# A backbone layer on eight cores: two forward gates moved into the first phase, the value product with its operands swapped, three adaLN groups on TensorE

## The chip, the cores and the metric

The kernel runs on the 8 cores of one Trainium2 chip, each core with the same program and its own data. No core talks to another. The metric is the time on the device of the slowest core, in microseconds (us), median over the runs.

## What is computed

One layer of a diffusion backbone over 512 latent tokens and 256 context tokens, width 2048, all in float32. What matters of the reference:

```python
sh1, sc1, g1, sh2, sc2, g2 = split(silu(c) @ w_ada + b_ada, 6)      # adaLN, also for c_ctx
h = rms_norm(x) * (1 + sc1) + sh1                                   # latent and context tokens
u, v, q, i, ff, fb, g = split(h @ w_in)                             # 7 blocks of 1024 columns
a = gelu(u) * (w_s @ rms_norm(gelu(v)) + b_s)                       # gMLP heads
f = lb + (1 - lb) * sigmoid(ff or fb)                               # gates of 8 recurrent heads
o = forward scan + backward scan of (q, 1 - f, i, log f)            # context first, then latent
y = rms_norm(o) * silu(g)
x = x + g1 * (concat(a, y) @ w_out)
h = rms_norm(x) * (1 + sc2) + sh2
x = x + g2 * (relu(h @ w_ff1) ** 2 @ w_ff2)
return rms_norm(x)
```

Heads 0 to 3 scan in raster order, heads 4 to 7 column by column.

## The kernel before

Each core computes the 64 output tokens of its own grid row, but needs the gates of all 768 tokens for every head, since the decays of the whole sequence stand between a key and its query. The weights come in **units** of 128 x 1024 float32 (512 KB), one DMA each, issued by SyncE (`load_unit`, L445). Units up to `U_VALUES` are numbered by `stream_order()`; the numbers set the order on TensorE, on ScalarE (`tasks`) and of the DMAs, and `STEP_AT` and `ADA_PLAN` hang steps of the recurrence on places (unit, eighth of it). There are four stages.

**First phase.** TensorE computes the first third of the adaLN product (64 tiles `ada1_w`, `ada1_quad`, L1202, four contraction tiles k to a quad), whose columns are cut in chunks (`CHUNKS`, four of 4 token tiles kt). When a chunk's quads are done, VectorE copies the row (L796), TensorE turns it into columns (`ada1_pick`, L1208), VectorE adds bias and gain (L800, L802) and scales the tokens of the chunk (L812), ScalarE adds the shift and rounds to the high part `h_hi` (L554), VectorE forms the low part `h_lo` (L817). `pair_tile` (L1231 to L1233) then multiplies the tile kt by the gate weights of heads 0 and 1: three matmuls (high x high, high x low, low x high) for each block of 128 columns and each part of the tokens, 512 columns wide for a forward gate, 512 and 256 for a backward gate. The gate weights are split too, by ScalarE (`hi`, L547) and GpSimd (L515). `pe.wait_ge(in_lo, 2 * kt + 2)` makes TensorE wait for a tile's tokens.

**Second phase** (units 8 to 135). Three kinds of unit alternate: `own` units (q, v, g, u for the core's own rows, 8 units for each half; `own_pair` L1257, and L1357 for v), `ada` units (second part of adaLN on TensorE, five groups of 8, `ada2_units` L1295) and `gate` units of heads 2 to 7 (L1379 to L1381; 4 per head, 8 tiles kt each). Into them the steps of the recurrence are placed: for every head six levels and a first one, each a small product on TensorE (`scores`, L1285 for raster heads, L1283 for column heads) between VectorE's `meet`, `grow` and `merge` (L973 to L1040), then `far_scores` (L1332). VectorE computes the rest of adaLN meanwhile, 44 columns of 128 in 88 halves (`ada(key)`, L839, as many at each key as `ADA_PLAN` says; tiles `ada_w`, three slots, loaded at L455). The ring of units has six slots.

**Values.** For both groups g of four heads and each kt, `mix_tokens` (L1430 to L1432) multiplies tokens by scores, ScalarE keeps the result (`p_sb`, L642) and `take_values` (L1444) multiplies the value weights by it, four products of 128 x 128 weights by 64 columns. In the first pass the tokens are turned too (`turn_tokens`, L1414), and head 7's steps run. The slots that `mix_tokens` of the second pass frees, from its fourth tile on (`wait_slot`, `mixed_tokens` 20, 24, 28, 32), take units of the last stage.

**Output and MLP.** 32 + 128 + 128 units through `own_pair` (L1257), a ring of 42 slots.

Of the kernel before, what the change touches and what calls it, by code (L numbers as in the profile page):

```python
# [22 lines left out]
ACT = mybir.ActivationFunctionType  # L23
# [22 lines left out]
CHUNKS = (4, 4, 4, 4)  # L46
# [18 lines left out]
ADA_COLUMNS, ADA_GROUPS = 44, 5  # L65
UNITS_AMONG_ADA1 = {15: (0, 1), 31: (2, 3), 47: (4, 5), 63: (6, 7)}
# [13 lines left out]

def stream_order():

    own = [("own", n, i) for n in range(len(OWN_GROUPS)) for i in range(8)]
    ada = [("ada", c, i) for c in range(ADA_GROUPS) for i in range(8)]
    order = [("pair", i) for i in range(8)] + own[:8]
    own = own[8:]
    for h in range(2, HEADS):
        places = iter([("gate", h, d, half) for d in range(2) for half in range(2)])
        pattern = "oooogoooogoooogoooog" if h == 2 else "aaaagaoaagaogoogoooo" if h == HEADS - 1 else "aaaagaoaagaooogoooog"
        for what in pattern:  # L90
            order.append(next(places) if what == "g" else own.pop(0) if what == "o" else ada.pop(0))
    assert not own and not ada
    return order
# [29 lines left out]
_f = [gate_at(2, 0, 0), gate_at(2, 0, 1)]  # L123
_b = [gate_at(2, 1, 0), gate_at(2, 1, 1)]
STEP_AT[0] = [(_f[0], 2), (_f[0], 4), (_f[0], 6), (_f[1], 0), (_f[1], 2), (_f[1], 4), (_f[1], 5), (_f[1], 7)]
STEP_AT[1] = [(_b[0], 3), (_b[0], 5), (_b[0], 7), (_b[1], 1), (_b[1], 3), (_b[1], 5), (_b[1], 7), (gate_at(3, 0, 0), 2)]
for _h in range(2, HEADS - 1):
    _b = [gate_at(_h + 1, 1, 0), gate_at(_h + 1, 1, 1)]
    STEP_AT[_h] = [(_b[0], 1), (_b[0], 3), (_b[0], 5), (_b[0], 7), (_b[1], 1), (_b[1], 3), (_b[1], 5)]
    STEP_AT[_h].append((gate_at(_h + 2, 0, 0), 2) if _h < HEADS - 2 else (gate_at(7, 1, 1) + 2, 0))  # L130
# [6 lines left out]
for _h in range(HEADS):  # L137
    _at = STEP_AT[_h]
    _before, _prep, _level, _end = {
        0: (8, 1, (1, 1, 1, 1, 1, 1, 1), 1), 1: (0, 2, (1, 1, 1, 1, 1, 1, 1), 1),  # L140
        7: (3, 2, (2, 2, 2, 2, 2, 2, 2), 4)}.get(_h, (2, 1, (0, 1, 0, 1, 0, 1, 0), 0))
# [9 lines left out]
for _m in range(1, len(ADA_UNIT)):  # L151
    ADA_UNIT[_m] = max(ADA_UNIT[_m], ADA_UNIT[_m - 1])
assert len(ADA_UNIT) == 2 * ADA_COLUMNS, len(ADA_UNIT)

def ring1_place(u):

    return u if u < 8 else u - EARLY
# [1499 lines left out]
```

## Time and profile before

| | us |
|---|---|
| median of 3 runs (range) | 1120.09 (1118.09 to 1122.15) |
| the profiled execution, whole | 1124.37 |
| its span, slowest core (6) | 1122.6 |
| spans of the 8 cores | 1100.2 to 1122.6 |
| busy: TensorE / weight loads | 941.6 / 547.2 |
| busy: VectorE / ScalarE / GpSimd | 404.8 / 201.4 / 110.4 |
| DMA | 321.85 MB, 287 GB/s in the mean |

Busy time is the time in which an engine has an instruction in work, and a busy share over the span is a mean over stages that have different limits. The granted clock is TensorE's: 1.00 is 2.4 GHz, 0.50 is 1.2 GHz. The table of the page cuts the span into 40 slices; the stretches of the next section are cut where the stages meet: the first phase ends at 170.4 us, the second at 558.9, the values at 690.

### The profile page before, as it was taken

What the parts mean: (1) busy time and instruction counts of PE and PEld (TensorE: products, weight loads), DVE (VectorE), ACT (ScalarE), POOL (GpSimd) and SP (SyncE); (2) the same over time, 40 slices, a digit from 0 to 9 for tenths busy, and PEclk for the clock granted to TensorE, in tenths of its full rate; (3) what the DMA queues carried; (4) which work ended last, traced back from release to release, by engine and by line L of the source; (5) the groups of instructions that cost most, each with busy time, mean ns of one, the idle gap of its engine ahead of it and who ended that gap; (6) DMA issues with size and microseconds to landing.
All of it is one profiled execution on the core that took longest, in us unless ns stands there. A gap on an engine that the chain in (4) does not pass through costs nothing.

```text
span 1122.6 us, 12924 instructions; the slowest of 8 cores (1100.2 to 1122.6 us)
## 1 busy us (share of the span) xinstructions
PE 941.6 (84%) x5140; PEld 547.2 (49%) x5140; DVE 404.8 (36%) x1064; ACT 201.4 (18%) x337; POOL 110.4 (10%) x68
## 2 busy tenths in 40 slices
PE   0689988899999999898989999999777776767675
PEld 0145563557577777676789997433222121212121
DVE  4454475565647383848478511110000000000001
ACT  5322233111122222122153311101000000000000
POOL 0013341010312122112000000000000000000000
PEclk9989988997899999998999999989999999999999
DMA  9999979988777887768358989999999999999996
GB/s 284 337 326 338 327 251 292 287 253 247 244 243 244 242 247 217 240 197 294 121 168 284 314 279 316 337 333 326 343 328 329 339 329 331 335 329 336 329 329 224
DMA packets 89101, 321.85 MB, mean 287 GB/s; under 512 B 11728, under 2 KB 11856, under 8 KB 88272
## 3 DMA queue, kind: packets, MB, share of 16 engines
q1 hardware_dynamic: 89040, 321.01, 88.1%
q8 instruction: 41, 0.67, 0.2%
q14 instruction: 20, 0.16, 0.0%
HBM read 320.45 MB, written 0.52 MB: 286 GB/s over the span
## 4 chain that ended last, share of the span: by engine, by line
DMA 38%; PE 35%; DVE 2%; SPq 2%; POOL 1%; ACT 1%; issue 1%; DVEq 0%
DMA ring<-in_w_stream 30%; PE bank L1257 8%; DMA raw<-in_w_gates 7%; PE bank L1379 5%; PE bank L1380 4%; PE bank L1381 4%; PE bank L1444 2%; PE bank L1283 2%; PE bank L1430 2%; PE bank L1431 2%; PE bank L1432 2%; DMA ada_w<-in_w_adat 1%; PE bank L1414 1%; SPq L445 1%; POOL lo L515 1%; PE bank L1474 1%
## 5 line engine op out<-in xcount | busy, mean ns | idle before, releaser
L1257 PE MATMUL bank<-ring,hid 128*64 128x512 f32 x512 | 136.1, 616 | 55.1 <-DMA ring<-in_w_stream 54.1
L1257 PE MATMUL bank<-ring,xs 128*64 128x512 f32 x512 | 130.1, 621 | 31.7 <-DMA ring<-in_w_stream 28.1
L515 POOL TENSOR_TENSOR lo<-raw,hi 128x512 fp32r<-128x512 f32 x64 | 110.2, 1743 | 424.0 <-ACT hi L547 424.0
L839 DVE SCALAR_TENSOR_TENSOR ada_w<-ada_w,c_row 128x1024 f32<-128x1024 f32 x88 | 111.0, 1269 | 112.9 <-DMA ada_w<-in_w_adat 112.8
L1379 PE MATMUL bank<-hl,hi 128*128 128x512 f32 x352 | 134.2, 381 | 18.5 <-POOL lo L515 18.5
L1380 PE MATMUL bank<-hl,hi 128*128 128x512 f32 x352 | 125.4, 356 | 0.0
L1381 PE MATMUL bank<-hl,lo 128*128 128x512 f32 x352 | 124.9, 355 | 0.0
L1257 PEld LDWEIGHTS bank<-ring,hid 128*64 128x64 f32 x512 | 26.0, 135 | 159.5 <-DMA ring<-in_w_stream 156.8
L1202 PE MATMUL bank<-ada_w,cs_wide 128*32 128x512 f32 x256 | 55.8, 645 | 43.8 <-DMA ada_w<-in_w_ada 43.5
L1379 PEld LDWEIGHTS bank<-hl,hi 128*128 128x128 f32 x352 | 69.3, 197 | 43.5 <-POOL lo L515 26.5
L1257 PEld LDWEIGHTS bank<-ring,xs 128*64 128x64 f32 x512 | 31.1, 138 | 117.7 <-DMA ring<-in_w_stream 88.4
L547 ACT ACTIVATE hi<-raw 128x1024 fp32r<-128x1024 f32 x32 | 33.8, 1057 | 291.8 <-DMA raw<-in_w_gates 291.8
L1380 PEld LDWEIGHTS bank<-hl,hi 128*128 128x128 f32 x352 | 70.0, 199 | 8.6 <-issue 0.2
L1381 PEld LDWEIGHTS bank<-hl,lo 128*128 128x128 f32 x352 | 69.7, 198 | 9.4
L1138 DVE SCALAR_TENSOR_TENSOR x<-bank,mod,x 128x64 f32<-128x64 f32 x16 | 3.4, 278 | 192.1 <-PE bank L1474 192.1
L1148 DVE TENSOR_TENSOR hid<-squares 128x256 f32<-128x256 f32 x16 | 6.8, 426 | 179.3 <-ACT squares L670 179.3
L663 ACT ACTIVATE turn_in<-bank 128x512 f32<-128x512 f32 x24 | 14.3, 597 | 285.2 <-PE bank L1257 285.2
L1430 PE MATMUL bank<-s_hi,hl 128*128 128x256 f32 x192 | 57.0, 297 | 0.0
L1432 PE MATMUL bank<-s_hi,hl 128*128 128x256 f32 x192 | 54.2, 282 | 0.0
L1431 PE MATMUL bank<-s_lo,hl 128*128 128x256 f32 x192 | 54.2, 282 | 0.0
L1202 PEld LDWEIGHTS bank<-ada_w,cs_wide 128*32 128x32 f32 x256 | 9.1, 111 | 79.5 <-issue 40.0
L1257 PE MATMUL bank<-raw,chunk 128*64 128x512 f32 x168 | 40.8, 611 | 0.9 <-DMA raw<-in_w_stream 0.7
(193 smaller groups left out, 1212.3 us busy)
## 6 DMA issues: line engine op xcount, KB each, us to landing
ring<-in_w_stream SPq DMA_DIRECT2D x288, 512.0 KB, 18.9
raw<-in_w_stream SPq DMA_DIRECT2D x114, 512.0 KB, 7.6
ada_w<-in_w_adat SPq DMA_DIRECT2D x88, 512.0 KB, 7.0
ada_w<-in_w_ada SPq DMA_DIRECT2D x64, 512.0 KB, 10.2
raw<-in_w_gates SPq DMA_DIRECT2D x32, 512.0 KB, 10.8
x_all<-in_xt SPq DMA_DIRECT2D x4, 1536.0 KB, 16.3
early<-in_w_stream SPq DMA_DIRECT2D x6, 512.0 KB, 12.1
chunk<-in_chunk_t SPq DMA_DIRECT2D x1, 1024.0 KB, 25.6
```

Source lines behind the costliest of these rows:

```text
L515: pool.tensor_tensor(lo_of(u)[:, half], raw_of(u)[:, half], hi_of(u)[:, half].bitcast(F32), ALU.subtract).then_inc(lo_done, 1)
L547: act.activation(hi_of(u), raw_of(u), ACT.Copy).then_inc(hi_done, 1)
L839: dve.scalar_tensor_tensor(w, w, 1.0, c_row[:, half], ALU.mult, ALU.mult, accum_out=sums[:, n:n + 1]).then_inc(ada_summed, 1)
L1202: mm = pe.matmul(B_ADA_ROWS[32 * a:32 * a + 32, 0:wide], cs_wide[:, k], ada1_w[n % ADA1_SLOTS][:, at:at + wide], start=(k < 2), stop=(k >= ...
L1257: mm = pe.matmul(dst[half * OWN:(half + 1) * OWN, :], src[:, 2 * i + half, 0:OWN], raw_of(u)[:, half * HALF:(half + 1) * HALF], start=firs ...
L1283: mm = pe.matmul(B_SCORE[:, b * OWN:(b + 1) * OWN], k[:, b * P:(b + 1) * P], q, start=True, stop=True)
L1379: pe.matmul(dst, wh, h_hi[:, kt, t], start=(kt == 0), stop=False)
L1380: pe.matmul(dst, wh, h_lo[:, kt, t], start=False, stop=False)
L1381: mm = pe.matmul(dst, wl, h_hi[:, kt, t], start=False, stop=(kt == KT - 1))
L1430: pe.matmul(dst, hh, s_hi[:, g, b], start=(b == 0), stop=False)
L1431: pe.matmul(dst, hh, s_lo[:, g, b], start=False, stop=False)
L1432: mm = pe.matmul(dst, hlow, s_hi[:, g, b], start=False, stop=(b == 5))
```

## The change

- `CHUNKS` is eight chunks of 2 tiles instead of four of 4. The `ada1` matmuls are 256 columns wide instead of 512 and twice as many. Row and columns of a chunk share one bank (`B_ADA1`), so the next chunk's first quad waits for the bias add of the one before.
- The first phase computes six blocks per kt instead of four: `PAIR_BLOCKS` adds the forward gates of heads 2 and 3. It has 12 units instead of 8. The backward context parts of heads 0 and 1 share a bank. Inside a kt the order is: blocks 0 and 1, the quads of the next chunk, blocks 2 and 3, the pick (odd kt), blocks 4 and 5.
- The second phase loses four gate units and two `ada` groups (ADA_GROUPS 5 to 3): 108 units instead of 128. `ADA_COLUMNS` is 52 instead of 44: VectorE has 104 halves instead of 88. `BETWEEN` says which units stand between gates, `STEP_AT` and `ADA_PLAN` are new.
- `take_values` has the kept product as the stationary operand (128 x 64) and the weights as the moving one (128 columns); two heads write the two halves of the output partitions. The result is then copied (`out_keep`) and turned (`turn_out`, two transposes per group).

```diff
-CHUNKS = (4, 4, 4, 4)
+CHUNKS = (2,) * 8
-ADA_COLUMNS, ADA_GROUPS = 44, 5
-UNITS_AMONG_ADA1 = {15: (0, 1), 31: (2, 3), 47: (4, 5), 63: (6, 7)}
+ADA_COLUMNS, ADA_GROUPS = 52, 3
+PAIR_BLOCKS = ((0, 0), (0, 1), (1, 0), (1, 1), (2, 0), (3, 0))
+PAIR_UNITS = KT * len(PAIR_BLOCKS) // 8
+BETWEEN = ("aaaa", "aaaa", "oooo", "oooo", "aaaa", "aaaa", "oooo", "oooo", "ooo", "aaa", "aaa", "aao", "oooo", "ooo", "ooo", "oo", "oo", "oooooo")
...
+    for between in ("ooooo", "ooooo", "oooooo") + BETWEEN:
+        order += [next(own) if what == "o" else next(ada) for what in between]
+        order += [gate for gate in (next(gates, None),) if gate]
...
+STEP_AT[0] = [(_b2[0], 5), (_b2[0], 7)] + [(_b2[0] + i, 0) for i in (1, 2, 3, 4, 5)] + [(_b2[1], 2)]
+STEP_AT[1] = [(_b2[1] + i, 0) for i in (3, 4, 5, 6)] + [(_b3[0], 1), (_b3[0], 3), (_b3[0], 5), (_b3[0], 7)]
...
-        7: (3, 2, (2, 2, 2, 2, 2, 2, 2), 4)}.get(_h, (2, 1, (0, 1, 0, 1, 0, 1, 0), 0))
+        (8, 0, (0, 1, 1, 1, 1, 1, 1), 1), (0, 1, (1, 1, 1, 1, 0, 1, 1), 1), (0, 1, (0, 1, 1, 1, 1, 1, 1), 0), (1, 1, (1, 1, 1, 1, 1, 1, 1), 0),
+        (0, 4, (1, 1, 1, 1, 1, 1, 1), 0), (0, 3, (0, 1, 1, 1, 1, 1, 1), 0), (0, 4, (1, 1, 1, 1, 1, 1, 1), 0), (2, 2, (2, 2, 2, 2, 2, 2, 2), 4))[_h]
...
             def ada1_quad(j, i):
                 if i == 0 and j:
-                    pe.wait_ge(ada1_rows, j)
+                    pe.wait_ge(mod1_ready, 2 * j - 1)
...
             for kt in range(KT):
-                j, u = max(j for j in range(len(CHUNKS)) if CHUNK_AT[j] <= kt), kt // 2
-                done, n = kt - CHUNK_AT[j], CHUNKS[j]
-                if j + 1 < len(CHUNKS):
-                    for i in range(4 * done // n, 4 * (done + 1) // n):
-                        ada1_quad(j + 1, i)
+                j = kt // 2
                 if kt == 0:
                     pe.wait_ge(root, 1)
                 pe.wait_ge(in_lo, 2 * kt + 2)
-                wait_unit(u)
-                pair_tile(u, kt, (0,))
-                if j + 1 < len(CHUNKS) and done == n - 1:
+                pair_tile(kt, (0, 1))
+                if j + 1 < len(CHUNKS):
+                    for i in range(2 * (kt % 2), 2 * (kt % 2) + 2):
+                        ada1_quad(j + 1, i)
+                pair_tile(kt, (2, 3))
+                if j + 1 < len(CHUNKS) and kt % 2:
                     ada1_pick(j + 1)
-                mm = pair_tile(u, kt, (1,))
+                pair_tile(kt, (4, 5))
...
                 for c in range(4):
+                    rows_, cols = slice(c % 2 * OWN, (c % 2 + 1) * OWN), slice(c // 2 * P, (c // 2 + 1) * P)
                     w = raw_of(u)[:, kt % 2 * HALF + c * P:kt % 2 * HALF + (c + 1) * P]
-                    mm = pe.matmul(O_BANKS[g][:, c * OWN:(c + 1) * OWN], w, p_sb[:, n % 2, c * OWN:(c + 1) * OWN], start=(kt == 0 and c == 0), stop=(kt == KT - 1), skip_group_check=True)
+                    mm = pe.matmul(O_BANKS[g][rows_, cols], p_sb[:, n % 2, c * OWN:(c + 1) * OWN], w, start=(kt == 0 and c < 2), stop=(kt == KT - 1), skip_group_check=True)
...
+            def turn_out(g):
+                pe.wait_ge(o_taken, g + 1)
+                for c in range(2):
+                    mm = pe.transpose(O_TURNED[g][:, c * P:(c + 1) * P], o_in[:, g, c * P:(c + 1) * P], IDENT)
+                mm.then_inc(o_turned, 1)
```

Three places of the order say what moved. The first is TensorE in the first phase, where one chunk ends and the next begins (`hl` are the tokens, `hi1` and `lo1` the split gate weights; `in_lo` counts low parts of tokens). Before, the pick, head 1's blocks, then the quads of the chunk after, and only then the block that waits for the new tokens:

```order
L1208 MATMUL bank3<-const_49,ada1_row_75 128x4 x3
L1231 MATMUL bank2<-hl_62,hi1_61 128x512 [waits lo_done]
L1232 MATMUL bank2<-hl_62,hi1_61 128x512
L1233 MATMUL bank2<-hl_62,lo1_159 128x512
L1231 MATMUL bank7<-hl_62,hi1_61 128x512
L1232 MATMUL bank7<-hl_62,hi1_61 128x512
L1233 MATMUL bank7<-hl_62,lo1_159 128x512
L1231 MATMUL bank5<-hl_62,hi1_61 128x256
L1232 MATMUL bank5<-hl_62,hi1_61 128x256
L1233 MATMUL bank5<-hl_62,lo1_159 128x256
L1202 MATMUL bank6<-ada1_w0_66,cs_wide_74 32x512 [waits ada1_landed0,ada1_rows]
```

and now the pick, six matmuls of blocks 4 and 5, and at once the block that waits for the new tokens (`in_lo`):

```order
L1253 MATMUL bank6<-const_49,ada1_row_75 128x4 [waits ada1_rows]
L1253 MATMUL bank6<-const_49,ada1_row_75 128x4
L1282 MATMUL bank0<-hl_62,hi1_61 128x512
L1283 MATMUL bank0<-hl_62,hi1_61 128x512
L1284 MATMUL bank0<-hl_62,lo1_160 128x512
L1282 MATMUL bank2<-hl_62,hi1_61 128x512
L1283 MATMUL bank2<-hl_62,hi1_61 128x512
L1284 MATMUL bank2<-hl_62,lo1_160 128x512
L1282 MATMUL bank3<-hl_62,hi1_61 128x512 [waits lo_done,in_lo]
L1283 MATMUL bank3<-hl_62,hi1_61 128x512
L1284 MATMUL bank3<-hl_62,lo1_160 128x512
```

The quads of the next chunk now come behind that block. Before there were three such places, now there are seven.

The second is TensorE in the second phase, at head 0's levels (`q_meet`, `k_meet`; `chunk` are the core's own tokens). Before, two tiles of a gate, or four own units, stood between two levels:

```order
L1285 MATMUL bank5<-q_meet_99,k_meet_98 64x64 [waits scores_merged,level_ready]
L1379 MATMUL bank0<-hl_62,hi1_61 128x512
L1380 MATMUL bank0<-hl_62,hi1_61 128x512
L1381 MATMUL bank0<-hl_62,lo1_159 128x512
```

and now there is one own unit between two of them:

```order
L1333 MATMUL bank5<-q_meet_99,k_meet_98 64x64 [waits scores_merged,level_ready,raw_landed2]
L1405 MATMUL bank3<-raw1_60,chunk_64 128x512 x2
L1333 MATMUL bank5<-q_meet_99,k_meet_98 64x64 [waits scores_merged,level_ready,raw_landed3]
L1405 MATMUL bank3<-raw1_60,chunk_64 128x512 x2
L1333 MATMUL bank5<-q_meet_99,k_meet_98 64x64 [waits scores_merged,level_ready,raw_landed4]
L1405 MATMUL bank3<-raw1_60,chunk_64 128x512 x2
```

What is behind a level on TensorE waits for VectorE there.

The third is VectorE at the last levels of a column head. Before, every second level had an adaLN half (L839) in it:

```order
L1006 TENSOR_TENSOR tot<-tot 128x2x2
L1010 TENSOR_TENSOR keys<-keys,tot 128x16x16 x2
L1016 TENSOR_TENSOR kq<-kq,tot 128x2x16 x2
L1040 COPY_PREDICATED score<-mask,bank 128x256
L973 COPY q_meet<-kq 128x32 x2
```

and now every level has one (L884):

```order
L1051 TENSOR_TENSOR tot<-tot 128x2x2
L1055 TENSOR_TENSOR keys<-keys,tot 128x16x16 x2
L1061 TENSOR_TENSOR kq<-kq,tot 128x2x16 x2
L1085 COPY_PREDICATED score<-mask,bank 128x256
L884 SCALAR_TENSOR_TENSOR ada_w,mod_52<-ada_w,c_row 128x1024
L1018 COPY q_meet<-kq 128x32 x2
```

The half stands between the merge of a level and the copies that the next one but one needs.

## Rows read from the trace of the kernel before

**Rows 1.** Stages: us; PE, PEld, DVE, ACT, POOL busy (count); clock, DMA share, GB/s.

```profile
68.30:146.00 77.70, 75.22 (x395) 41.94 (x396) 29.62 (x59) 18.61 (x35) 19.91 (x8) 1.00 1.00 329
146.00:170.40 24.40, 20.90 (x96) 17.50 (x97) 20.21 (x34) 8.23 (x15) 12.10 (x4) 0.83 0.73 230
170.40:558.90 388.50, 362.17 (x2052) 258.53 (x2052) 230.90 (x694) 78.34 (x113) 72.61 (x48) 0.94 0.77 240
...
652.00:1122.60 470.60, 368.46 (x1737) 136.06 (x1736) 27.47 (x77) 31.77 (x67) 0.00 (x0) 0.98 0.98 324
```

**Rows 2.** The chain that ended last, where its bound changes: start, us, what.

```profile
762.51 20.64 DMA ring<-in_w_stream
```

**Rows 3.** Value product and last sums, cores 5, then 6: ns, first to last start.

```profile
L1444 PE MATMUL bank<-p_sb,raw x256: 221/275/275, 551.5 to 668.5; 128*128 128x64 f32 x128
...
L1480 PE MATMUL bank<-squares,const x64: 275/275/476, 702.5 to 1095.1; 128*128 128x64 f32 x64
...
L1444 PE MATMUL bank<-p_sb,raw x256: 221/275/275, 570.5 to 690.1; 128*128 128x64 f32 x128
...
L1480 PE MATMUL bank<-squares,const x64: 275/275/323, 725.5 to 1117.5; 128*128 128x64 f32 x64
```

**Rows 4.** Timeline, last chunk of the first phase: start, us, instruction, [idle].

```profile
146.64 0.95 PE L1208 MATMUL bank<-const,ada_row 128*128 128x4 f32 x8
...
147.84 1.22 DVE L802 TENSOR_TENSOR mod<-mod,const 128x8 f32<-128x8 f32 x1
...
152.94 0.80 PE L1231 MATMUL bank<-hl,hi 128*128 128x512 f32 x1 [3.50 <-DVE hl L817]
```

**Rows 5.** Timeline of PE, the chunk border at 89.3 us: the waiting block.

```profile
96.93 0.50 PE L1231 MATMUL bank<-hl,hi 128*128 128x512 f32 x1
```

**Rows 6.** Timeline of PE, first pick and first tiles kt.

```profile
59.21 1.16 PE L1208 MATMUL bank<-const,ada_row 128*128 128x4 f32 x8 [0.86 <-DVE ada_row L796]
...
68.38 0.47 PE L1231 MATMUL bank<-hl,hi 128*128 128x512 f32 x1
...
71.12 0.39 PE L1232 MATMUL bank<-hl,hi 128*128 128x512 f32 x1
71.35 0.39 PE L1233 MATMUL bank<-hl,lo 128*128 128x512 f32 x1
...
72.02 2.51 PE L1202 MATMUL bank<-ada_w,cs_wide 128*32 128x512 f32 x16
```

**Rows 7.** Two stretches behind waits of TensorE (columns as in rows 1).

```profile
152.90:159.50 6.60, 6.56 (x19) 5.39 (x20) 6.60 (x13) 4.78 (x8) 5.86 (x1) 0.54 0.43 157
456.00:463.00 7.00, 7.00 (x34) 6.08 (x33) 6.76 (x15) 1.06 (x1) 1.91 (x3) 0.76 0.68 238
```

**Rows 8.** Timeline of PE: v units, ada units, own units.

```profile
201.65 7.06 PE L1357 MATMUL bank<-raw,chunk 128*128 128x512 f32 x16
...
405.27 0.64 PE L1295 MATMUL bank<-raw,cs_row 128*32 128x256 f32 x8
...
421.19 3.65 PE L1257 MATMUL bank<-raw,chunk 128*64 128x512 f32 x16
```

**Rows 9.** Waits of TensorE, 170.4 to 590 us: in total, times, longest.

```profile
PE bank L1379 <- POOL lo L515: 18.5, 8, 3.5
```

**Rows 10.** VectorE, merges with one adaLN half between: raster, then column head.

```profile
199.56 0.21 DVE L1040 COPY_PREDICATED score<-mask,bank 64x64 f32<-64x64 uint8 x1
...
201.87 0.21 DVE L1040 COPY_PREDICATED score<-mask,bank 64x64 f32<-64x64 uint8 x1
...
413.87 0.44 DVE L1040 COPY_PREDICATED score<-mask,bank 128x256 f32<-128x256 uint8 x1
...
417.07 0.44 DVE L1040 COPY_PREDICATED score<-mask,bank 128x256 f32<-128x256 uint8 x1
```

**Rows 11.** The chain, two turns of the second pass over the values.

```profile
655.15 0.84 PE bank L1444 x8
658.20 0.84 PE bank L1444 x8
```

More of the change, by code:

```diff
@@ L78 @@
 TURNED = [n for n, (kind, _) in enumerate(OWN_GROUPS) if kind != "v"]
+BETWEEN = ("aaaa", "aaaa", "oooo", "oooo", "aaaa", "aaaa", "oooo", "oooo", "ooo", "aaa", "aaa", "aao", "oooo", "ooo", "ooo", "oo", "oo", "oooooo")
 def stream_order():
[L83 to L92, printed above, removed]
+    own = iter([("own", n, i) for n in range(len(OWN_GROUPS)) for i in range(8)])
+    ada = iter([("ada", c, i) for c in range(ADA_GROUPS) for i in range(8)])
+    gates = iter([("gate", h, d, half) for h in range(2, HEADS) for d in ((0, 1) if h >= RASTER_HEADS else (1,)) for half in range(2)])
+    order = [("pair", i) for i in range(PAIR_UNITS)] + [next(own) for _ in range(8)]
+    for between in ("ooooo", "ooooo", "oooooo") + BETWEEN:
+        order += [next(own) if what == "o" else next(ada) for what in between]
+        order += [gate for gate in (next(gates, None),) if gate]
+    assert next(own, None) is None and next(ada, None) is None and next(gates, None) is None
     return order
@@ L153, with group_step, next_gate @@
 assert len(ADA_UNIT) == 2 * ADA_COLUMNS, len(ADA_UNIT)
+def group_step(c):
+    end = UNIT_AT["ada", c, 7]
+    h = min(h for h in STEP_AT if STEP_AT[h][1][0] > end)
+    return h, min(i for i in range(1, STEPS) if STEP_AT[h][i][0] > end)
+ADA_STEP = {group_step(c): c for c in range(ADA_GROUPS)}
+assert all(i <= 3 for _, i in ADA_STEP)
+def next_gate(n):
+    return min((u for u in GATE_OF if u > own_end(n)), default=None)
 def ring1_place(u):
[L158 removed]
+    return u if u < PAIR_UNITS else u - EARLY
 def ring1_unit(place):
[L162 removed]
+    return place if place < PAIR_UNITS else place + EARLY
 RING2 = [("hi", i) for i in range(HI1)] + [("keys", i) for i in range(2)] + [("ada", i) for i in range(5)]
@@ L558, in _ @@
             for kt in range(KT):
-                if kt % 2 == 0 and kt >= 4:
-                    hi(kt // 2)
+                for u in range(2, PAIR_UNITS):
+                    if kt == (8 * u + 8) // len(PAIR_BLOCKS) - 1:
+                        hi(u)
                 tokens_hi(kt)
@@ new lines, in pair_tile @@
+                    c = slice(place * P, (place + 1) * P)
+                    wh, wl = hi_of(u)[:, c], lo_of(u)[:, c]
+                    for dst, t in parts:
+                        start = first and (j != 3 or t.start == CTX)
+                        pe.matmul(dst, wh, h_hi[:, kt, t], start=start, stop=False, skip_group_check=True)
+                        pe.matmul(dst, wh, h_lo[:, kt, t], start=False, stop=False, skip_group_check=True)
+                        mm = pe.matmul(dst, wl, h_hi[:, kt, t], start=False, stop=last, skip_group_check=True)
```

196 lines of the change are left out of this document (107 added, 89 removed).

## Prediction

> **What bounds the kernel now.** I read the stages first, since no share of the whole span says anything here. [Rows 1] show four of them. From 68.3 to 146 us both bounds meet: TensorE is busy for 75.2 of 77.7 us at a granted clock of 1.00 (2.4 GHz), and the DMA share is 1.00 too. From 146 to 170.4 us the DMA has done its part of the first phase, and TensorE works alone at 0.83. In the second phase the DMA share is 0.77 and TensorE is busy for 362 of 388.5 us at 0.94, so it sets the time. From 652 us on the DMA share is 0.98 to the end, and the chain of waits [rows 2] is a chain of DMA pieces from 762.5 us on.
>
> That last stage has a fixed length. In [rows 3] core 5 starts its last value product at 668.5 us and its last sum at 1095.1, core 6 at 690.1 and 1117.5: 426.6 and 427.4 us apart, though one is 22 us ahead of the other. So what the first three stages lose or gain reaches the end one to one, and the question is how long they get.
>
> **First phase.** The change gives it 2 x 16 forward blocks more and cuts the adaLN columns in eight chunks. The order shows what this does to the border of two chunks. The new chunk's tokens can only be made behind the pick. In [rows 4] the pick ends at 147.59 us (146.64 + 0.95) and the first block that needs the tokens starts at 152.94: 5.35 us for VectorE, ScalarE and VectorE again, and behind head 1's blocks TensorE sat idle for 3.50 of them. This is the border at which before had no quad left to put in between. At the others a quad stood there, and [rows 5] have no idle time ahead of the block at all. Now no border has one: behind the pick come blocks 4 and 5 alone, and the quads of the next chunk stand behind the waiting block. Seven borders wait.
>
> Now the pace. Matmuls of 512 columns start 0.23 us apart [rows 6]; a forward block of three costs 0.70 us, a backward one with its 256 wide part 1.05. A kt has four forward and two backward blocks, 4.9 us, a chunk of two 9.8. A quad of the old kind, four tiles, takes 2.51 us [rows 6]; eight tiles 5.0. (The `ada` units, which have the new width of 256, take 0.56 us for a tile [rows 8], which would make 4.5. I take the row of the same operands.) The pick has half the columns of 0.95 us: 0.5. The wait is 5.35 - 1.4 of blocks 4 and 5 = 3.95 us.
>
> Behind a wait the clock is low. After the 3.5 us of rows 4 TensorE ran for 6.6 us at 0.54, mostly 1.2 GHz, which loses 3.0 us; another wait was followed by 7.0 us at 0.76, 1.7 us lost [rows 7]. I take 2.0, nearer the second, since the new borders are like the first but a part of the low stretch may fall in the wait. A chunk then takes 9.8 + 5.0 + 0.5 + 3.95 + 2.0 = 21.25 us, more than its eight tiles and one and a half units need from the DMA (9.5 x 1.59 = 15.1 us: 512 KB at the 329 GB/s of rows 1), so the DMA no longer sets any of it.
>
 By that rule, were each border's slow stretch as long as the first of rows 7, the seven would lose 21 us instead of 14, and the sum below would be 7 us higher; the two stretches of rows 7 differ, so I stay between them.
>
> The start comes earlier: the first pick is at 59.21 us and needs 16 tiles; 8 tiles less are 12.7 us, 46.5. From it to the first block is 9.17 us [rows 6], so 55.7. Seven chunk periods are 148.8, the last chunk has no quads, 9.8. End: 214.3 us instead of 170.4, **+44**. From below: wait 2.9 (L802 took 1.22 us in rows 4 and may take a fifth of it), quads 4.5, no clock lost, start 52.8: 186, +16. From above: 23.6 us a chunk with 3.3 of clock: 231, +61.
>
> **Second phase.** Removed from TensorE: the same 32 forward tiles, 32 x 0.70 = 22.4 us, and 16 `ada` units of 0.56 = 9.0 [rows 8]. TensorE waited 18.5 us in eight places for a gate unit's low parts [rows 9]; with 20 gate units instead of 24 I take 3 off. Added to VectorE are 16 halves of 1.2 us. Where they bind: a raster level with a half in it takes 2.31 us from merge to merge [rows 10]. TensorE now has one v unit and the 0.3 us level between two levels of heads 0 and 1, 7.06 / 4 + 0.3 = 2.07 us [rows 8], at seven places: +1.7 us. The column levels take 3.20 us [rows 10] against two tiles kt and a score, 2.1 + 0.84: at most 0.3 short, which the own units between the two halves of a gate cover; 0. Should that cover go, 4 heads x 6 x 0.3 = 7 us. The DMA has 34 loads (20 units, 14 adaLN halves) around head 4's gates, 54 us at 1.59, where TensorE has as much work: +2. Sum: -22.4 - 9.0 - 3 + 1.7 + 2 = **-31**; bounds -45 (all of rows 9 goes with the work) and -15. SyncE's queue is the same but for the numbers; GpSimd and ScalarE have as many units to split as before.
>
> **Values.** In the second pass a turn is 3.05 us, 0.84 of it the value product [rows 11]. The nearest row for the new form is an own unit, two products of 64 output rows side by side, 512 columns wide, in 0.91 us [rows 8]: 128 columns are 0.23, two such pairs 0.45. Each turn is 0.39 us shorter. Only those up to the fourth tile of the second pass count, since there the slots for the DMA-bound stage come free: 20 x 0.39 = 7.8, less 0.8 for the two transposes and their copy: **-7**. Bounds: 0 if the pairs run one after the other, -12.5 for all 32. The four adaLN halves more at the end lie beside it.
>
> **Sum.** +44 - 31 - 7 = +6 us on the profiled execution's 1124.4 (span 1122.6): 1130.4. That execution was 4.3 above the median of 1120.1, so the forecast is **1126**.
>
> **The rivals.**
> - *The clock holds at the borders* (0.13). For it: the waits are short, and the dense stretch of rows 1 ran at 1.00. Against it: both of rows 7. 14 us less: 1112.
> - *The border costs little and the change is faster* (0.14). The place is the wait for `in_lo`; if VectorE's part is done in 4.3 us because GpSimd isn't in the way, the quads take 4.5 and the clock holds, a chunk is 17.2 us instead of 21.25: 28 us less, **1098**. It decides from 5.1 us of wait and lost clock at a border down (mine is 5.95); against it speaks that nothing in the new order stands between the pick and the waiting block but 1.4 us.
> - *The second phase is paced by VectorE and the DMA* (0.15). For it: 104 halves instead of 88, one in every level. Against it: VectorE is busy for 231 of 388.5 us now. Column levels +7, the DMA's stretch around head 4 and the gates behind it +7: 1140.
> - *The value products don't run side by side* (0.13), so the change doesn't do there what it says: 0.84 us a turn as before, 1133. The own units speak against it.
>
> **How the numbers follow.** My own case has 0.45 and lies between 1116 and 1137: by 1 us of wait or lost clock either way at each border (7 us) and 4 us in the rest. About 0.3% (3.4 us) is what a measurement of this kernel can tell from no change. Faster (under 1116.7): the second rival and the first, and 0.04 of my case: 0.31. The same: 0.15, from my case. Slower: the other 0.26 of my case and the last two rivals: 0.54. The range reaches from 1099, which leaves out half of the second rival, to 1145, beyond which lies the edge of the third.
>
> **What would show it.** The first phase ends near 214 us, with seven waits of 3 to 4 us for L862 (the new number of VectorE's low part) in the timeline, the DMA share between 68 and 200 us near 0.75, and the clock in the slices there under 1.00. The second phase takes about 358 us; waits for merges (L1085) stand ahead of the raster levels. The value product takes 0.45 us a turn. The last stage is again 427 us from the last value product, or a few more where the second pass got ahead of the DMA. I am wrong if the first phase ends before 195 us or if the time from 170 us on isn't the same work less 31 us.

## The result, and the profile after

The changed kernel takes **1132.8 us** (median of 4 runs, 1130.1 to 1135.3) against 1120.5 of the kernel before on the same chip: ratio 1.0112, 95% interval 1.0086 to 1.0139, **slower by 1.1%**. Ratios compare executions in the usual, faster state of the chip, each with the kernel before on its own chip. The profiled execution took 1134.2 us; the slowest core there is core 2 with a span of 1132.4, the others lie between 1104.8 and 1125.6. That is 9.8 us above the profiled execution of the kernel before (1124.4).

The first thing to make of two traces of a staged kernel is a table by stage. For each core I took the first and the last start of four lines, as in [rows 3]: the last block of the first phase (L1284), the first and last value product (L1494), the last sum (L1538). Medians over the 8 cores, in us, for both kernels and for the experiments told below:

| kernel | first phase, from first block | its end | second phase, to first value product | first to last value product | last value product to last sum | first value product to last sum |
|---|---|---|---|---|---|---|
| before | 100.1 | 169.1 | 394.4 | 117.9 | 426.7 | 545.4 |
| changed | 151.6 | 208.9 | 358.1 | 122.8 | 428.2 | 550.7 |
| e1_values | 100.2 | 169.8 | 395.4 | 116.2 | 430.1 | 546.7 |
| e2_ring | 153.3 | 210.8 | 358.4 | 123.5 | 428.9 | 552.5 |
| e3_shift | 116.8 | 174.3 | 362.1 | 124.0 | 430.4 | 554.8 |
| e4_fill | 139.3 | 196.9 | 361.0 | 123.5 | 430.8 | 553.7 |
| e5_less4 | 153.9 | 211.1 | 356.5 | 119.4 | 428.1 | 546.7 |
| e6_groups5 | 117.0 | 173.9 | 393.4 | 113.1 | 419.9 | 533.0 |
| e7_oldtake | 117.0 | 173.6 | 365.1 | 126.7 | 425.4 | 550.8 |
| e8_groups4 | 117.0 | 174.1 | 377.2 | 113.1 | 420.9 | 534.0 |
| e9_half | 129.7 | 186.9 | 358.3 | 122.6 | 427.8 | 550.0 |
| e10_groups4_old | 118.1 | 175.2 | 379.8 | 117.1 | 419.8 | 536.9 |

(A row's medians need not add up: each is a median of its own.) The rows come from several chips: e1 to e4 from one, e5 to e7 from a second, e8 and e9 from a third, e10 from a fourth. Where two kernels have the same code in a stage, the rows show how far a difference can be trusted: changed, e2_ring and e5_less4 have 151.6, 153.3 and 153.9 us in the first phase, changed and e2_ring 550.7 and 552.5 from the first value product on. The change costs 39.8 us in the first phase, gives 36.3 back in the second, and loses 5.3 from the first value product on, where it was to win 7.

The stages in the changed kernel, core 2 (columns as in [rows 1]):

```profile
57.30:175.00 117.70, 98.24 (x693) 68.74 (x692) 40.45 (x72) 22.23 (x40) 21.15 (x16) 0.87 0.83 248
76.13:77.00 0.87, 0.87 (x4) 0.74 (x5) 0.87 (x1) 0.00 (x0) 0.87 (x1) 1.00 1.08 278
96.10:101.30 5.20, 5.20 (x25) 3.48 (x29) 2.02 (x2) 0.00 (x0) 1.08 (x1) 0.50 0.40 127
210.30:561.00 350.70, 323.09 (x1820) 234.06 (x1821) 243.60 (x739) 76.99 (x111) 62.12 (x40) 0.96 0.77 257
628.00:672.00 44.00, 35.82 (x320) 32.22 (x320) 18.55 (x31) 10.77 (x24) 0.00 (x0) 0.95 0.87 274
699.00:1132.00 433.00, 327.87 (x1419) 96.41 (x1414) 25.30 (x75) 25.68 (x53) 0.00 (x0) 0.99 0.97 325
```

The kernel before, the same core over the first of these stretches:

```profile
57.30:175.00 117.70, 105.51 (x534) 60.89 (x532) 60.44 (x108) 35.47 (x63) 37.57 (x16) 0.97 0.95 310
```

The first phase is no longer dense: the granted clock falls from 0.97 to 0.87, the DMA share from 0.95 to 0.83, and in [rows 1] the middle of it had 1.00 for both. The stretch from 628 to 672 us is new: TensorE is busy for only 35.8 of 44 us.

The timeline of core 2, from the first pick to the first border of two chunks (start, us, instruction, idle time ahead of it):

```profile
47.44 1.02 PE L1253 MATMUL bank<-const,ada_row 128*128 128x4 f32 x4 [2.22 <-DVE ada_row L841]
55.68 0.76 PE L1282 MATMUL bank<-hl,hi 128*128 128x512 f32 x1 [7.22 <-DVE hl L862]
...
66.60 1.93 PE L1247 MATMUL bank<-ada_w,cs_wide 128*32 128x256 f32 x32
...
70.33 0.51 PE L1253 MATMUL bank<-const,ada_row 128*128 128x4 f32 x4
...
76.13 0.50 PE L1282 MATMUL bank<-hl,hi 128*128 128x512 f32 x1 [3.80 <-DVE hl L862]
```

The pick comes at 47.44 (it was 59.21 in [rows 6]) and the first block at 55.68. At the border the pick starts at 70.33 and the waiting block at 76.13: 5.8 us, of which 3.80 idle. In [rows 4] it was 6.3 and 3.50. The same 3.8 us stand at all seven borders of this core, 26.6 us. Behind the second of them, from 96.1 to 101.3 us, the row further up has the clock at 0.50, which is 1.2 GHz. Behind the first it is still 1.00 from 76.13 to 77 us and falls then. The rows taken half a microsecond apart show such a fall behind each of the seven waits of this core, followed by 3 to 5.5 us of work at half clock, 31 us in all.

TensorE's waits in the second phase, 210.3 to 566 us (in total, times, longest):

```profile
PE bank L1331 <- DVE score L1082: 8.5, 3, 5.6
PE bank L1427 <- POOL lo L542: 5.1, 3, 2.6
PE bank L1333 <- DVE score L1085: 3.5, 3, 1.4
```

The wait for a gate unit's low parts, 18.5 us in [rows 9] on core 6, is 5.1 here on core 2; as a median over the cores it falls from 16.2 to 3.8. In its place the column heads' products wait three times for VectorE, 8.5 us (L1331; on the cores 8.4 to 11.6, none before).

The chain of waits between 636 and 672 us (start, us, what):

```profile
636.43 6.45 DMA ada_w<-in_w_adat
...
645.40 5.16 DMA ada_w<-in_w_adat
...
651.85 4.43 DMA ada_w<-in_w_adat
656.35 1.11 issue
658.89 1.02 SPq L472
660.56 11.29 DMA raw<-in_w_stream
671.90 1.12 PE bank L1494 x8
```

Read it upward. A value product at 671.90 waited for its unit, which took 11.29 us from issue to landing; SyncE had issued it only after a row of other loads, and those had waited for the last adaLN halves, which come through three slots at the pace of transfer and sum. TensorE stood idle for 8.2 us; on the other cores the longest such wait is 5.2 to 6.8. Core 3 in four kernels, the value product's waits for its unit (in total, times, longest): before, changed, then e1_values and e5_less4, which are told below:

```profile
PE bank L1444 <- DMA raw<-in_w_stream: 0.8, 2, 0.6
PE bank L1494 <- DMA raw<-in_w_stream: 5.6, 2, 5.2
PE bank L1455 <- DMA raw<-in_w_stream: 1.4, 2, 1.2
PE bank L1499 <- DMA raw<-in_w_stream: 3.8, 1, 3.8
```

Over the 8 cores these totals are 0 to 0.9 us before, 5.5 to 9.2 in the changed kernel, 1.3 to 5.0 in e1_values and 1.5 to 6.5 in e5_less4.

And the value product itself, in the second pass. Of the kernel before:

```profile
657.92 0.28 PE L1432 MATMUL bank<-s_hi,hl 128*128 128x256 f32 x1
658.04 1.00 PE L1444 MATMUL bank<-p_sb,raw 128*128 128x64 f32 x8
658.85 0.36 PE L1430 MATMUL bank<-s_hi,hl 128*128 128x256 f32 x1
659.05 0.28 PE L1431 MATMUL bank<-s_lo,hl 128*128 128x256 f32 x1
```

and of the changed one:

```profile
636.48 0.28 PE L1480 MATMUL bank<-s_hi,hl 128*128 128x256 f32 x1
636.69 0.66 PE L1494 MATMUL bank<-raw,p_sb 128*64 128x128 f32 x8
637.28 0.39 PE L1478 MATMUL bank<-s_hi,hl 128*128 128x256 f32 x1
637.50 0.28 PE L1479 MATMUL bank<-s_lo,hl 128*128 128x256 f32 x1
...
639.62 0.66 PE L1494 MATMUL bank<-raw,p_sb 128*64 128x128 f32 x8
```

From the product to the next instruction it was 0.81 us and is 0.59. But from the last mixing product to it was 0.12 and is 0.21, and a turn (636.69 to 639.62) is 2.93 instead of the 3.05 of [rows 11]. So 0.12 us a turn, not 0.39.

### The profile page after: what moved, and what is told of

Its sections match the earlier page's. It is cut to its first block, busy times and chain, and to the rows that moved or that the text cites. A ratio compares the mean times of both kernels' runs of the same rounds, so it can differ in the third digit from the quotient of the medians.

```text
span 1132.4 us, 13214 instructions; the slowest of 8 cores (1104.8 to 1132.4 us)
## 1 busy us (share of the span) xinstructions
PE 916.5 (81%) x5264; PEld 542.2 (48%) x5264; DVE 424.6 (38%) x1104; ACT 204.0 (18%) x341; POOL 94.3 (8%) x68
## 4 chain that ended last, share of the span: by engine, by line
DMA 41%; PE 29%; DVE 3%; issue 1%; SPq 1%; ACT 1%; POOL 0%; DVEq 0%
DMA ring<-in_w_stream 30%; PE bank L1305 7%; DMA ada_w<-in_w_adat 7%; PE bank L1427 3%; PE bank L1428 3%; PE bank L1429 3%; DMA raw<-in_w_gates 2%; PE bank L1331 2%; PE bank L1462 2%; DVE ada_w L884 2%; PE bank L1478 2%; DMA raw<-in_w_stream 1%; PE bank L1479 1%; PE bank L1480 1%; PE bank L1494 1%
## 5 line engine op out<-in xcount | busy, mean ns | idle before, releaser
L884 DVE SCALAR_TENSOR_TENSOR ada_w<-ada_w,c_row 128x1024 f32<-128x1024 f32 x104 | 131.5, 1275 | 65.6 <-DMA ada_w<-in_w_adat 65.2
L542 POOL TENSOR_TENSOR lo<-raw,hi 128x512 fp32r<-128x512 f32 x64 | 94.1, 1491 | 446.3 <-ACT hi L574 446.3
L1427 PE MATMUL bank<-hl,hi 128*128 128x512 f32 x320 | 118.0, 369 | 7.4 <-POOL lo L542 5.1
L1428 PE MATMUL bank<-hl,hi 128*128 128x512 f32 x320 | 111.7, 349 | 0.0
L1429 PE MATMUL bank<-hl,lo 128*128 128x512 f32 x320 | 111.3, 348 | 0.0
L1282 PE MATMUL bank<-hl,hi 128*128 128x512 f32 (+1 forms) x128 | 53.8, 421 | 33.8 <-DVE hl L862 33.8
L1427 PEld LDWEIGHTS bank<-hl,hi 128*128 128x128 f32 x320 | 62.9, 197 | 23.8 <-POOL lo L542 10.0
L1247 PE MATMUL bank<-ada_w,cs_wide 128*32 128x256 f32 x512 | 39.3, 452 | 36.4 <-DMA ada_w<-in_w_ada 36.4
L1428 PEld LDWEIGHTS bank<-hl,hi 128*128 128x128 f32 x320 | 63.1, 197 | 7.9 <-issue 0.5
L1429 PEld LDWEIGHTS bank<-hl,lo 128*128 128x128 f32 x320 | 63.0, 197 | 7.8
L1284 PE MATMUL bank<-hl,lo 128*128 128x512 f32 (+1 forms) x128 | 50.6, 395 | 0.0
```

Source lines behind the costliest of these rows:

```text
L542: pool.tensor_tensor(lo_of(u)[:, half], raw_of(u)[:, half], hi_of(u)[:, half].bitcast(F32), ALU.subtract).then_inc(lo_done, 1)
L884: dve.scalar_tensor_tensor(w, w, 1.0, c_row[:, half], ALU.mult, ALU.mult, accum_out=sums[:, n:n + 1]).then_inc(ada_summed, 1)
L1247: mm = pe.matmul(B_ADA1[32 * a:32 * a + 32, 0:wide], cs_wide[:, k], ada1_w[n % ADA1_SLOTS][:, at:at + wide], start=(k < 2), stop=(k >= KT ...
L1282: pe.matmul(dst, wh, h_hi[:, kt, t], start=start, stop=False, skip_group_check=True)
L1284: mm = pe.matmul(dst, wl, h_hi[:, kt, t], start=False, stop=last, skip_group_check=True)
L1427: pe.matmul(dst, wh, h_hi[:, kt, t], start=(kt == 0), stop=False)
```

## The experiments

### The value product alone

**e1_values** is the kernel before with this part of the change:

```diff
-mm = pe.matmul(O_BANKS[g][:, c * OWN:(c + 1) * OWN], w, p_sb[...], start=(kt == 0 and c == 0), ...)
+mm = pe.matmul(O_BANKS[g][rows_, cols], p_sb[...], w, start=(kt == 0 and c < 2), ...)
...
+                act.activation(o_in[:, g, 0:4 * OWN], O_BANKS[g][:, 0:4 * OWN], ACT.Copy).then_inc(o_taken, 1)
...
+                    mm = pe.transpose(O_TURNED[g][:, c * P:(c + 1) * P], o_in[:, g, c * P:(c + 1) * P], IDENT)
```

> The kernel before with the swapped value product alone (and the transposes behind it). In the trace of the changed kernel a value product holds TensorE for 0.59 us a turn and a turn of the second pass is 2.93 us long instead of 3.05 (the prediction had 0.45 and 2.66). Theory 'smaller than predicted': 16 turns of the first pass x 0.25 and 4 x 0.12 of the second, less 0.8 for the transposes, is 3 to 4 us: the ratio to the kernel before is 0.997. The prediction's term: 7 us less, 0.994. Rival 'the product was hidden': 1.000. In each case the last value product of a core stands 0, 3 or 7 us earlier behind its first one than 119 us.

Measured: ratio 1.0004 (0.9979 to 1.003). From the first to the last value product it takes 116.2 us instead of 117.9, and from there to the last sum 430.1 instead of 426.7. The ratio says "the product was hidden". Part of the gain goes at once into the waits for value units, 1.3 to 5.0 us a core where before they were 0 to 0.9. The longer last stage may be the chip's: e3_shift and e4_fill, from the same chip, have 430.4 and 430.8 too. That the stream of transfers hides the gain fits the waits and is argued, not isolated.

### The load ahead of which SyncE waits

**e2_ring**:

```diff
                 load_unit(U_VALUES + i)
+            load_unit(U_VALUES + 11)
             load_ahead(5)
-            for i in range(11, 16):
+            for i in range(12, 16):
```

> The changed kernel, with value unit 11 loaded ahead of the five loads that wait in SyncE's queue for the last adaLN half. Theory: the wait of TensorE for the values (5 to 8 us, once a core, at the unit that stands behind these loads) is what made the stage of the values 121 to 124 us long instead of 119; without it the stage is 8 to 10 us shorter, and 3 to 8 us of that reach the end, since the DMA has the same bytes to move: 1125 to 1130 against the changed kernel's 1132.8. Rival 'the DMA sets it anyway' (its share is 0.87 from 628 us and 1.00 from 672 on): the wait goes and the time is within 2 us of 1132.8. Second rival: the wait moves to the next unit (12) and the adaLN halves end later, 1133 or more.

Measured: 1.0144 (1.0107 to 1.018), an interval that holds the changed kernel's 1.0112, on a chip where the first phase took 1.7 us longer. The stretch from first to last value product stays at 123.5 us, and TensorE still waits for values, 9.1 us in three places on the slowest core. So my theory that one load stood in the wrong place of the queue fell, and the second rival, in which the wait moves on, comes nearest. The chain above shows the order in which things came, not a delay that could be taken out alone.

### Four transfers less

**e5_less4** leaves out the transfers of the last four adaLN halves (`load_ada` returns for them; VectorE sums old data instead).

> The changed kernel without the transfers of the last four adaLN halves; VectorE still makes the four sums, from halves that are already there, so their 512 output columns of the modulation are left wrong. Theory: from the first value product on the DMA's bytes set the time (the changed kernel has four halves more there than the kernel before, 4 x 1.59 = 6.4 us, and takes 551 us from the first value product to the last sum instead of 545). Then this stretch is 545 us again and the time 6 us less than the changed kernel's, 1126 to 1127, a ratio to before of about 1.006. Rival 'only the last wait in SyncE's queue counts': the halves come through a loop of three slots at 2 to 2.5 us each, and 8 to 10 us go. Rival 'TensorE sets the stage': nothing goes, 1133.

Measured: from the first value product to the last sum 546.7 us instead of 550.7, and 545.4 in the kernel before. TensorE's waits for value units fall from 5.5 to 9.2 us a core (median 7.7) to 1.5 to 6.5 (median 4.9). Both point to some 3 to 4 us for the four transfers together with the waits for them in SyncE's queue, which this run does not separate: about 1 us each instead of my 1.59. The whole time does not show it. I expected a ratio of 1.006, and it is 1.0115 (1.0074 to 1.0156), with an interval of more than 4 us on either side and a first phase 2.3 us longer on this chip. So the cost of the four halves is made likely by the rows, not shown by the time.

### The borders

**e4_fill** keeps the wait and gives TensorE something to do in it:

```diff
+                if kt and kt % 2 == 0:
+                    pe.wait_ge(mod1_ready, 2 * j + 1)
+                    for _ in range(30):
+                        pe.matmul(B_ADA1[:, 264:HALF], h_hi[:, 0, 0:P], h_hi[:, 0, 0:HALF - 264], start=True, stop=True)
                 pe.wait_ge(in_lo, 2 * kt + 2)
```

> The changed kernel with 30 matmuls of 248 columns on an unused part of a bank in each of the seven borders, so that TensorE does not stand still there (the wait itself stays; nothing reads their result). Theory of the prediction: 2 us of lost clock at each border come back, 14 us less, 1119, and the granted clock between 62 and 210 us rises from 0.87 to about 1.00. Theory by the trace of the changed kernel: slow stretches cost about 1.3 us a border, 9 us less, 1124. Rival 'the clock falls for another reason than the wait': the clock stays at 0.87 and the time at 1133 or above.

Measured: 1.0039 (1.0016 to 1.0062), 8 us under the changed kernel. (The second phase and the stretch from the first value product on are 3 us longer each than the changed kernel's. Whether the shift or the chip does that is open: e9_half gains more ahead, on another chip, and loses nothing there.) The granted clock of the first phase, core 2:

```profile
57.30:175.00 117.70, 115.33 (x932) 90.12 (x931) 46.06 (x78) 25.20 (x45) 24.07 (x18) 0.99 0.88 280
```

It is 0.99 where the changed kernel has 0.87, and the first phase is 139.3 us long instead of 151.6. The waiting block starts 5.8 us behind the pick as before, so the border itself is no shorter. **The fallen clock cost 12.3 us, 1.76 a border**, against the changed kernel's row, and 14.0 and 14.6 against e2_ring and e5_less4, which have the same first phase: 1.8 to 2.1 a border. The prediction had 2.0. The Trainium skill ("TensorE: Matmul & The Clock Gate", section "HAM oscillation") has a burst behind a long enough wait start at half clock every time, with a loss of half the slow time. The trace agrees in part. The clock fell behind every one of the seven waits of core 2, but behind three of them the block started at full clock and lost it about 1 us later. Half of the 31 us of slow work would be 2.2 us a border as an estimate, beside the 1.8 to 2.1 measured.

**e9_half** has the pick ahead of blocks 2 and 3:

```diff
-                pair_tile(kt, (2, 3))
                 if j + 1 < len(CHUNKS) and kt % 2:
                     ada1_pick(j + 1)
+                pair_tile(kt, (2, 3))
                 pair_tile(kt, (4, 5))
```

> The changed kernel with the pick ahead of head 1's blocks instead of behind them, so that 3.15 us of work stand between pick and waiting block instead of 1.4. In the trace of the changed kernel VectorE has the row copied 1.3 us before the pick; the copy itself ends 0.5 us behind the last quad. Theory of the prediction (a fixed chain from the pick, about 5.3 us, less the work that is put over it): the wait at each border falls from 3.8 to 2.1 us, 0.5 us of wait appear ahead of the pick, so seven borders give back 8 us, perhaps 3 more of clock: 1121 to 1125. Rival 'the chain stretches with the work over it' (VectorE and GpSimd in each other's way): waits of 3 us or more stay, 1130. Rival 'the clock is all': with two waits a border the clock gets worse and nothing is gained, 1133.

Measured: 0.9948 (0.9917 to 0.9979), 18 us under the changed kernel and more than I expected (1121 to 1125; it is 1113). Core 2, waits of TensorE from 57 to 186 us:

```profile
PE bank L1282 <- DVE hl L862: 11.3, 7, 2.1
PE bank L1253 <- DVE ada_row L841: 3.8, 7, 0.5
```

15.1 us instead of 7 x 3.8 = 26.6. Four of the waits for the tokens are 2.1 us, as expected, and three only 1.0, which the runs don't explain; 0.5 us stand ahead of each pick, as expected. The first phase is 21.9 us shorter, though. The other 10 us go with the clock:

```profile
57.30:175.00 117.70, 104.60 (x811) 75.13 (x809) 47.92 (x87) 27.26 (x49) 24.69 (x18) 0.97 0.96 293
```

It is 0.97 beside waits of 1.0 to 2.1 us. I had expected 3 us from it: seven shorter waits lost almost nothing of the clock, where seven of 3.8 us lost 12 to 15.

**e3_shift** moves the quads one kt ahead, so that a whole kt and two quads stand behind each pick:

```diff
                 pair_tile(kt, (0, 1))
-                if j + 1 < len(CHUNKS):
-                    for i in range(2 * (kt % 2), 2 * (kt % 2) + 2):
-                        ada1_quad(j + 1, i)
+                if j + 1 + kt % 2 < len(CHUNKS):
+                    for i in range(2) if kt % 2 else range(4) if kt == 0 else range(2, 4):
+                        ada1_quad(j + 1 + kt % 2, i)
                 pair_tile(kt, (2, 3))
-                if j + 1 < len(CHUNKS) and kt % 2:
+                if j + 1 < len(CHUNKS) and kt % 2 == 0:
                     ada1_pick(j + 1)
```

> The changed kernel, with the adaLN quads of the first phase one kt earlier, so that each pick is followed by a whole kt and two quads (9.9 us of work) instead of 1.4 us. Theory: the borders of the chunks are the loss of the first phase, 3.8 us of wait and about 1 us of clock at each of seven; then a chunk takes 9.8 + 4.5 + 0.5 = 15 to 16 us instead of 20.5, close to the 15.1 us that its loads need from the DMA, and the first phase ends near 180 us instead of 210: 1100 to 1107. Rival 'the DMA takes over': the DMA share there was 0.79 of 148 us, so no more than 31 us less, and if the tiles then come late at every quad only half of it: 1115. Rival 'the wait is only moved' (for the halves of the pair units or for VectorE): a wait of 2 us or more stays at each border and the time is over 1120.

Measured: **0.9833 (0.9806 to 0.986)**, 1106.0 us: faster than the kernel before by 1.7%, and by 27 us than the changed one (31 by the two ratios). No border waits. Instead the quads wait a little for their tiles; core 2, 60 to 175 us:

```profile
PE bank L1247 <- DMA ada_w<-in_w_ada: 5.9, 7, 1.5
```

```profile
57.30:175.00 117.70, 111.80 (x853) 81.28 (x853) 61.41 (x100) 31.57 (x53) 29.48 (x20) 0.98 0.94 306
```

The first phase shrinks by 34.8 us: 26.6 of wait and 12.3 of clock go, 5.9 of waiting for tiles come, which makes 33.0. The DMA share is 0.94, so this phase is close to its next bound. The second phase is 4 us longer than the changed kernel's and the stretch from the first value product on too (554.8 us instead of 550.7). As in e4_fill, from the same chip, the runs don't say whether the shift or the chip does that.

### What the value product is worth in the better kernel

**e7_oldtake** is e3_shift with the value product of before (e1's diff undone).

> The kernel of e3_shift with the value product and what follows it as in the kernel before (no swapped operands, no transposes). Theory by e1_values (ratio 1.000) and by the transfers that set the time from the first value product on: no difference, 1104 to 1108. Prediction's term: 7 us more, 1113. Rival 'the swapped form costs': 1 to 3 us less, since the copy, the transposes and their waits go.

Measured: 0.9841 (0.9804 to 0.9877), the same as e3_shift. From first to last value product 126.7 us instead of 124.0, from there 425.4 instead of 430.4 (on another chip). The waits for value units are 3.1 to 8.1 us a core instead of 6.6 to 9.7: the slower product waits less.

### adaLN groups on TensorE

**e6_groups5** is e3_shift with

```diff
-ADA_COLUMNS, ADA_GROUPS = 52, 3
+ADA_COLUMNS, ADA_GROUPS = 44, 5
```

an order (`BETWEEN`) that fits them in and no half left behind head 7's levels; **e8_groups4** is the same with 48 and 4, the fourth group around head 7's gates, and four halves left. Both orders were written for these runs and are not the one of the kernel before.

> The kernel of e3_shift with five adaLN groups on TensorE and 44 columns on VectorE as before the change, and no half left for the stretch behind head 7's levels (12 in the change). Theory: from the first value product on, 12 halves less are 19 us of DMA, so that stretch falls from 555 to about 540 us (not under the 545 minus 8 halves that its TensorE needs), while the second phase takes 9 us more for its 16 units on TensorE and 3 to 6 less for VectorE's halves: 6 to 10 us less than e3_shift's 1106, ratio to before 0.977. Rival 'the second phase is paced by TensorE to the last us': +9 there and 555 to 549 behind it, 1109. Rival 'the DMA has no room in the second phase either' (its share there is 0.79): the gain behind is lost ahead, 1106.

> The kernel of e3_shift with four adaLN groups on TensorE (the fourth around the gates of head 7), 48 columns on VectorE and four halves instead of 12 behind head 7's levels. e6_groups5 had its stretch from the first value product to the last sum at 533 us instead of 555, all of it TensorE's own 113 us up to the last value product, and its second phase at 393 us instead of 362. Theory 'the transfers, not the sums': this one lies between, 546 and about 372, so 1107 (ratio 0.984). Rival 'only the order written for e6 was bad, where groups stood right ahead of gates': the second phase takes its 8 units x 0.56 = 4.5 us more and no more than that, and the time is 1101. Rival 'each group costs 15 us of second phase': 546 and 378, 1112.

Measured: e6 0.999 (0.9968 to 1.0011), e8 0.9876 (0.9829 to 0.9924). I had expected 0.977 and 0.984, so e6 missed and e8 lies inside its interval, by errors of its two stages that in part cancel. From the first value product on the direction was right and the gain too small: 533.0 and 534.0 us instead of 554.8, where I had about 540 and 546. In the second phase e6 took 31.3 us more where I had 9, and e8 took 15.1 more, where the theory had 10: some 15 a group, as e8's last rival said. TensorE's part of a group is 8 x 0.56 = 4.5. In e6 the granted clock of the second phase is 0.92 (0.96 in e3_shift), and 14.9 us of waiting for the low parts of gate units are back, 6.4 in e3_shift. Which of clock, transfers (a group has 8 more loads) and the order sets the 15 us is open. All told e8_groups4 is no better than e3_shift as far as the intervals tell, and e6_groups5 is worse.

In e8_groups4 all cores have 113.1 or 113.2 us from first to last value product (core 5; ns, first to last start):

```profile
L1494 PE MATMUL bank<-raw,p_sb x256: 272/273/323, 556.3 to 669.4; 128*64 128x128 f32 x128
```

No wait for a transfer stands in them: here TensorE alone sets the stretch, so here the value product can be weighed. **e10_groups4_old** is e8_groups4 with the old one (its row, of core 1, stands below):

> The kernel of e8_groups4 with the old value product. In e8 the stretch from the first value product to the last is 113.1 us on every core, without a wait for a transfer, where in the changed kernel it is 123 us with waits for values of 5 to 9 us. Theory 'the product counts only where TensorE sets the stretch': here it does, the old form holds TensorE 0.84 us a turn instead of 0.59, and the stretch becomes 113.1 + 16 x 0.25 + 15 x 0.12 = 119 us; of these 6 us a part is given back behind it, where the transfers set the time (420.9 us in e8, 427 in the kernel before): 2 to 6 us slower than e8, ratio 0.989 to 0.993. Rival 'it is always hidden': 113 us, and 0.9876. Prediction's price (0.39 us a turn): 12 us longer, 0.998.

```profile
L1483 PE MATMUL bank<-p_sb,raw x256: 221/275/275, 560.8 to 677.8; 128*128 128x64 f32 x128
```

Measured: 117.1 us on every core, 4.0 more: **0.125 us a turn over 32 turns is what the swapped form is worth**, a third of the price of my prediction, 0.39. Of the 4.0 us, 1.1 are given back behind (419.8 us instead of 420.9), and the time, 0.983 (0.9787 to 0.9874), isn't told apart from e8's. I had expected 119 us and a ratio of 0.989 to 0.993, slower than e8's; the stretch is near that, the ratio is not.

These two runs also take the stretch of the changed kernel apart. TensorE's own time for it is 117.1 us with the old product and 113.1 with the new one. The kernel before has 117.9, hardly more than its own. The changed kernel has 122.8, 9.7 more than its own; 5.5 to 9.2 of that are waits for value units (median 7.7). So the product did gain its 4 us there, and the waits took more than twice that.

## Why the prediction came out as it did

The forecast was slower, by +6 us on the sum. Measured are 12.3 between the medians and 9.8 between the two profiled executions, whose stages these are. The sign held and the size is up to double. By the stages of the table:

- **First phase: +44 forecast, +39.8 measured.** The start came 11.9 us earlier (12.7 forecast). A chunk takes 20.4 us instead of 21.25, since the wait was 3.8 (3.95), the clock lost 1.8 to 2.1 (2.0), and two kt with their quads a little less than forecast. That the borders are the price of this change is shown from both sides: with the clock held 12.3 us go (e4_fill), with the wait cut 22 (e9_half), with both gone 34.8 (e3_shift). The rival "the clock holds at the borders" fails on e4_fill. The rival "the border costs little" fails too: it cost 5.6 to 5.9 us where by the forecast's sum the change turned to a gain only under 5.1. Two sums of the prediction don't come out of their terms. That rival's chunk of 17.2 us leaves out the 0.5 of the pick: with it 17.7, 25 us less, 1101 instead of 1098. And the bound from above has 23.6 us a chunk where wait 3.95 and clock 3.3 add up to 22.55, which is +53 and not +61. Neither changes the forecast.
- **Second phase: -31 forecast, -36.3 measured.** I had taken 3 us off for the waits for low parts [rows 9]; the traces have 12 less in that row (medians over the cores, 16.2 and 3.8). Against it stand 8.5 us of waits for VectorE at the column heads on core 2, 9.6 as a median, which I had set at 0 with "4 heads x 6 x 0.3 = 7 us should that cover go": they are there, in three places. The third rival (VectorE and the DMA pace the phase, 1140) had its mechanism in part and not its price. The 1.7 us more for the raster levels did not come: their products waited 3.7 us before and 3.3 after (medians, L1285 and L1333). The granted clock of the stage is 0.98 instead of 0.96 (medians over the cores). The term was mis-sized by 5 us, the one for the low parts alone by 9.
- **Values: -7 forecast, +4.9 measured up to the last value product, +5.3 up to the last sum.** This is the step of the forecast that failed, in two places, and that the total came so near is luck: the first two stages turned out 4 and 5 us better than forecast, this one 12 us worse. "Two such pairs 0.45" was too low: the product holds TensorE for 0.59 us and 0.09 more ahead of it, so that a turn gains 0.12 (0.125 by e8 and e10) instead of 0.39. And "the four adaLN halves more at the end lie beside it" was wrong: TensorE waits 5.5 to 9.2 us a core for value units, where before it waited at most 0.9. Without the four it is 1.5 to 6.5 (e5_less4), and with four halves left of e3_shift's twelve there is no such wait at all (e8_groups4). A faster product does not change the time of the whole (e1_values, e7_oldtake). I had read in [rows 1] that the DMA share was 0.98 from 652 us on and taken the fixed 427 us [rows 3] as a stage of its own; but the loads were behind before the share showed it (0.87 from 628 to 672 us in the changed kernel). And the last stage is not fixed either: 419.8 to 420.9 us in e6, e8 and e10, where no half or only four are left. The stretch that goes by the transfers begins earlier, at the first value product.
- **The last stage** is 428.2 us instead of 426.7, inside what the prediction allowed. The 430 us of e1, e3 and e4 are all from one chip, so they don't show that the second pass got ahead of the transfers.
- The rival "the value products don't run side by side, so 1133" gave the number nearest to the measured one, by another way. As an estimate from the v units of [rows 8] (16 matmuls of 512 columns in 7.06 us), eight of 128 columns one behind another would take 0.88 us. They take 0.59, so they do run side by side in part, and still save little.

The Trainium skill ("TensorEngine Tiling (Array Packing)", section "When to Use Tiling") names this swap, 64 columns to the stationary side and two tiles side by side, for a matmul with 64 moving columns. The rows show how little it pays here: 0.81 us fall to 0.59, and 0.09 us more stand ahead of it. What those 0.09 us are no run here shows.

## What to carry to other kernels

Ask of every pick, fold or copy that gates the next piece of work how much work of the same engine stands between it and the first instruction that waits for it; here moving quads by one kt, with no work added or removed, was worth 27 us between the medians and 31 by the ratios, more than the whole change cost. An engine's saving counts in the stage whose last wait is its own: where transfers set the time, count transfers, and count from the place where they fall behind, not from where their share reaches 1. And make the table by stage with one row per experiment: it says in which stage a change acts, and TensorE's waits beside it say why. But keep to differences larger than those between rows of the same code: here up to 2.3 us in the first phase.

## What was not expected of the hardware

- Seven waits of 3.8 us cost 12 to 15 us of clock (0.87 in the stretch); waits of 1.0 to 2.1 us at the same places, with one of 0.5 ahead of the pick, left it at 0.97. Shortening the wait by half gave nearly all of the clock back.
- Work of TensorE that nobody reads (e4_fill, seven times some 3.6 us) made the kernel faster by 8 us, by holding the clock alone.
- A swapped product of 64 x 128 operands takes 0.59 us for four heads, where an own unit with 64 stationary and 512 moving columns [rows 8] had let me expect 0.45: these short matmuls of 128 columns didn't reach the rate of the 512 wide ones.
